# Order of the first loads, filler products and split first pieces in the opening of a two-layer streaming encoder

## The chip, the cores and the metric

The kernel runs on one core of one Trainium2 chip. The metric is the device time of one execution in microseconds (us). Before the change it is 1116.72 us, the median of three runs (1116.68 to 1118.07).

## What is computed

The reference is two layers of an encoder over 256 prompt tokens and 32 sample tokens with the same weights. Only the opening of the first layer matters here:

```python
mod = jax.nn.silu(c) @ w_mod + b_mod
shift1, scale1, gate1, shift2, scale2, gate2 = [m[:, None, :] for m in jnp.split(mod, 6, axis=-1)]
h = rms_norm(x, g1) * (1 + scale1) + shift1
(a_q, a_k, a_v, a_qi, a_ki, a_w, b_u, b_v, c_q, ...) = split_cols(h @ w_in)
```

All of it is float32. The first 2048 columns of `w_mod` (shift1, scale1) are needed before the first product with `w_in` can be finished; x is 1024 x 288, the two groups of tokens side by side.

## The kernel before

**Weights.** All projection weights arrive as pieces of 128 x 1024 floats (512 KB), one piece for one output tile of 128 rows. A piece is loaded into one of four slots of `raw` by SP's queue (`load_piece`), ScalarE (ACT) copies it rounded to fp32r into `whi` (`high(q)`, which signals hi_ready), and GpSimd (POOL) subtracts, `wlo = raw - whi` (`low(slot, q)`, L598, which signals lo_ready). TensorE (PE) then makes three products for each of the 8 row blocks k: whi with the high part of the input, whi with its low part, wlo with its high part: 24 matmuls to a tile (`product`, L701 to L703). A slot of `raw` is loaded again when lo_ready has counted its old piece, and a slot of `whi` is written again when piece_done says that PE is through with the old tile. RING is 4, AHEAD is 3.

**The opening.** The modulation is a vector product. Its weights are 16 pieces `first[0..15]`, 512 KB each; pieces 8 to 15 give scale1, pieces 0 to 7 shift1. SP issues, in this order: c, x, the early constants, the vectors `mvec`, `first[8..15]`, `first[0..4]`, piece 0 of the stream (L496), `first[5..7]`, pieces 1 to 3 (piece 2 as two half transfers, L507), the late constants (L521, 1238 KB), `fg` (L522); then, once the modulation is there (mod_ready), `vec`, `wsp`, `lfp` (L526 to L528); then piece 4 when lo_ready has counted piece 0, piece 5 after piece 1, a pair of later modulation pieces (`mraw`, 1024 KB), piece 6 after piece 2, and so on. PE takes `first` in pairs n: `mod_quad` (L655) is eight matmuls of 512 columns for two pieces, in four column strips. It takes pairs 4 to 7 into bank 0, then `mod_turn` (L664), which turns the sums from rows to columns after VectorE (DVE) has copied them (L1654), then pairs 0 to 3 into bank 1 and a second `mod_turn`. `sum_squares` (L671) is one float32 product of 288 columns with the matrix of ones, which the trace shows as two matmuls.

**The first products.** The six first tiles (NI = 6, q = 0 to 5) are not taken with the normalised h but with u = x * (g1 * (1 + scale1)), whose high part `oh` and low part `ol` need only the scale half; the shift enters as two more columns of `oh` and `ol` (the gap), so PE works on 290 columns. When shift1 is there (L1661, mod_ready), ACT writes the gap of `oh` (L1302, first_gap) and POOL that of `ol` (L633); only then may tile 0 start (first_gap 2). DVE's `scale_tile` (L1753, L1756) multiplies the finished tile by the root factor in PSUM, ACT's `take_scaled` (L1294) puts it into `proj` and frees the bank. Tiles alternate between banks 0 and 1, so tile 3 waits until tile 1 is taken. Between the tiles DVE makes the normalised h by blocks k (`normed`, IN_CHUNKS says which k behind which tile), ACT rounds it to `hh` (`norm_high`, L1287) and POOL makes `hl` (`norm_low`, L616). Tile 6 (q = 6) is the first that takes `hh` and `hl` (L739 to L741); each of its eight terms waits for hl_ready of its own k.

**Order on the in-order engines, layer 0.** ACT: `high(0)`, `high(1)`, wait for mod_ready, the gap, `high(2)` to `high(4)`, then for each t of the six tiles `take_scaled(t)`, `high(t + 5)` (to t = 3), `norm_high` of its chunk. POOL: `low` 0, wait for first_gap, the gap, `low` 1 and 2, then `low` 3, 4, 5, hl 0, `low` 6, hl 1 to 3, `low` 7, hl 4 to 7, then `low` 8 and on. DVE: waits for the late constants (consts_loaded) before `scale_tile(0)`; behind tile 3 it rotates the index key (`rotate(0)`, L1792 to L1794), behind tile 5 `rotate(1)` (L1796 to L1798), `spread_key`, `rotate(2)`, the mask of `wsp` (L1996), the small weights (L1991, L1992), for which PE's L1056 waits. Behind tile 3 PE has the swaps (L760, L763), whose first one waits for the late constants on PE. One such swap is a float32 product of 288 columns. Behind tile 5 it has L1044, behind tile 6 L1048, behind tile 7 `index_dots` (L774) and L1056.

## Time and profile before

| | us |
|---|---|
| median of three runs | 1116.72 |
| the profiled execution | 1117.62 |
| its span | 1115.7 |
| PE busy in the span | 1085.5 (97%) |
| POOL busy | 698.9 (63%) |
| ACT busy | 596.5 (53%) |
| DVE busy | 558.7 (50%) |

The span is the time from the first to the last instruction of the core; the execution's own time lies 1.9 us above it. All times of the rows below are microseconds from the span's start. PE's share is high because its busy time counts overlapping matmuls; whether PE stands still at a place is read from the idle time in square brackets in its timeline and from the chain of waits. PEclk is the clock that TensorE was granted, as a share of 2.4 GHz: 0.5 is 1.2 GHz. A row of a timeline that ends in xN merges N instructions.

### The profile page before, as it was taken

To read this page: it belongs to the slowest core of one execution; us is meant where nothing else is said; L and a number is where in the kernel's file an instruction comes from. 1 tells how busy PE (TensorE), PEld (TensorE's weight loads), DVE (VectorE), ACT (ScalarE), POOL (GpSimd) and SP (SyncE) were. 2 spreads that over 40 slices of the span, in tenths; PEclk is the share of its full clock that TensorE was granted. 3 is DMA by queue.
4 is the path that set the end of the run, shared out by engine and by line. 5 is a ranking of instruction groups with operands and counts; after the bars stand their busy time and mean duration, and the time that the engine had idled before them with its cause. 6 is when DMAs were issued, how large, how long until landed. Compare 5 with 4: busy or idle time off the path is not lost.

```text
span 1115.7 us, 23003 instructions
## 1 busy us (share of the span) xinstructions
PE 1085.5 (97%) x8264; PEld 990.9 (89%) x8264; DVE 558.7 (50%) x1337; ACT 596.5 (53%) x1114; POOL 698.9 (63%) x319
## 2 busy tenths in 40 slices
PE   4999999999999999999999999999999999999996
PEld 0787888887999999999998788878999999999996
DVE  4557514556257755453247562445636785555212
ACT  3464545445446766555456444554554676555542
POOL 0865544545467887778877454444656788777882
PEclk9799999999999999999999999999999999999999
DMA  9955655757654354545566555574644435444542
GB/s 358 352 177 199 233 203 192 285 165 257 219 185 159 138 188 153 174 162 176 170 212 251 204 206 213 203 247 165 202 121 135 166 135 188 154 178 157 185 162 77
DMA packets 85695, 214.97 MB, mean 193 GB/s; under 512 B 13336, under 2 KB 33376, under 8 KB 85360
## 3 DMA queue, kind: packets, MB, share of 16 engines
q1 hardware_dynamic: 85616, 213.88, 55.0%
q8 instruction: 54, 0.88, 0.3%
q14 instruction: 25, 0.20, 0.1%
HBM read 208.80 MB, written 5.05 MB: 192 GB/s over the span
## 4 chain that ended last, share of the span: by engine, by line
PE 89%; DVE 5%; DMA 2%; ACT 2%; SPq 1%; issue 1%; DVEq 0%; POOL 0%; ACTq 0%
PE ps L739 11%; PE ps L715 11%; PE ps L711 11%; PE ps L712 11%; PE ps L740 10%; PE ps L741 10%; PE ps L655 4%; PE ps L701 3%; PE ps L703 3%; PE ps L702 3%; PE ps L1151 2%; DMA first<-mod_first 1%; PE ps L649 1%; DVE hup L1717 1%; DMA raw<-stream 1%; SPq L489 1%
## 5 line engine op out<-in xcount | busy, mean ns | idle before, releaser
L598 POOL TENSOR_TENSOR wlo<-raw,whi 128x1024 fp32r<-128x1024 f32 x282 | 674.7, 2397 | 392.4 <-ACT whi L1245 334.5
L1245 ACT ACTIVATE whi<-raw 128x1024 fp32r<-128x1024 f32 x202 | 211.3, 1053 | 91.7 <-PE ps L715 59.9
L739 PE MATMUL ps<-hh,whi 128*128 128x288 f32 x816 | 249.3, 306 | 0.8 <-ACT gb L1328 0.6
L740 PE MATMUL ps<-hl,whi 128*128 128x288 f32 x816 | 241.8, 296 | 0.0
L741 PE MATMUL ps<-hh,wlo 128*128 128x288 f32 x816 | 241.3, 296 | 0.0
L739 PEld LDWEIGHTS ps<-hh,whi 128*128 128x128 f32 x816 | 153.7, 188 | 38.5 <-issue 34.6
L712 PE MATMUL ps<-ol,whi 128*128 128x290 f32 x576 | 156.9, 297 | 0.0
L711 PE MATMUL ps<-oh,whi 128*128 128x290 f32 x576 | 156.7, 297 | 0.0
L740 PEld LDWEIGHTS ps<-hl,whi 128*128 128x128 f32 x816 | 153.9, 189 | 0.0
L741 PEld LDWEIGHTS ps<-hh,wlo 128*128 128x128 f32 x816 | 153.8, 188 | 0.0
L711 PEld LDWEIGHTS ps<-oh,whi 128*128 128x128 f32 x576 | 108.9, 189 | 0.0
L712 PEld LDWEIGHTS ps<-ol,whi 128*128 128x128 f32 x576 | 108.7, 189 | 0.0
L1553 ACT ACTIVATE conv<-ps,vec 128x290 f32<-128x290 f32 x88 | 52.2, 594 | 96.2 <-DVE ps L2152 96.2
L1328 ACT ACTIVATE gb<-ps,vec 128x288 f32<-128x288 f32 x64 | 32.1, 502 | 131.8 <-PE ps L741 131.8
L711 PE MATMUL ps<-fah,whi 128*128 128x290 f32 x352 | 95.9, 297 | 0.0
L712 PE MATMUL ps<-fal,whi 128*128 128x290 f32 x352 | 95.8, 297 | 0.0
L715 PE MATMUL ps<-oh,wlo 128*128 128x290 f32 x576 | 90.0, 299 | 0.0
L2154 DVE SCALAR_TENSOR_TENSOR conv<-ps,vec,conv 128x290 f32<-128x290 f32 x88 | 45.7, 519 | 80.0 <-ACT tail L1557 80.0
L1252 ACT ACTIVATE whi<-raw 128x1024 fp32r<-128x1024 f32 x80 | 84.7, 1059 | 0.0
L715 PEld LDWEIGHTS ps<-oh,wlo 128*128 128x128 f32 x576 | 82.2, 189 | 0.0
L701 PE MATMUL ps<-oh,whi 128*128 128x288 f32 (+1 forms) x224 | 68.1, 304 | 1.1 <-POOL ol L633 1.1
L703 PE MATMUL ps<-oh,wlo 128*128 128x288 f32 (+1 forms) x224 | 67.8, 302 | 0.0
(281 smaller groups left out, 1920.3 us busy)
## 6 DMA issues: line engine op xcount, KB each, us to landing
raw<-stream SPq DMA_DIRECT2D x228, 512.0 KB, 4.3
mraw<-stream SPq DMA_DIRECT2D x40, 1024.0 KB
raw<-stream SPq DMA_DIRECT2D x88, 128.0 KB, 4.9
raw<-stream SPq DMA_DIRECT2D x24, 384.0 KB, 5.3
first<-mod_first SPq DMA_DIRECT2D x16, 512.0 KB, 11.4
raw<-stream SPq DMA_DIRECT2D x28, 256.0 KB, 5.2
o_proj<-proj SPq DMA_DIRECT2D x12, 288.0 KB
kvk<-keys_t SPq DMA_DIRECT2D x6, 512.0 KB, 4.1
```

The costliest lines, as they stand in the source:

```text
L598: nc.gpsimd.tensor_tensor(wlo[:, slot, :], raw[:, slot, :], whi[:, slot, :].bitcast(F32), ALU.subtract).then_inc(lo_ready, 1)
L701: mm(out, whi[:, slot, a:b], high, start=(i == 0 and wcols[2]), stop=False)
L703: last = mm(out, wlo[:, slot, a:b], high, start=False, stop=(i == n - 1 and wcols[3]))
L711: mm(out, whi[:, slot, i * P:(i + 1) * P], high, start=(i == 0 and first), stop=False)
L712: mm(out, whi[:, slot, i * P:(i + 1) * P], low, start=False, stop=False)
L715: last = mm(out, wlo[:, slot, i * P:(i + 1) * P], high, start=False, stop=(i == len(terms) - 1 and final))
L739: mm(out, whi[:, slot, w], high, start=(i == 0), stop=False)
L740: mm(out, whi[:, slot, w], low, start=False, stop=False)
L741: last = mm(out, wlo[:, slot, w], high, start=False, stop=(i == len(terms) - 1))
L1245: A(whi[:, slot, :], raw[:, slot, :], ACT.Copy).then_inc(hi_ready, 1)
L1252: A(whi[:, slot, :], raw[:, slot, :], ACT.Copy).then_inc(hi_ready, 1)
L1553: A(conv[:, u, :], ps[:, bank, 2:2 + CC], ACT.Identity, scale=vec[:, at(V_CONV + 2 * 2 * FT + g * FT)], bias=vec[:, at(V_CB + g * FT)])
```

## The change

On SP's queue piece 0 is issued behind all of `first` (the shift half comes first) and not between `first[4]` and `first[5]`. PE gets `keep_awake(n)`: n float32 products of 288 columns with the matrix of ones into bank 3, whose result nobody reads; they stand behind pairs 6 and 7 of the scale half (2 and 1 of them), behind its turn (2), behind pairs 0 to 3 (2, 2, 2, 1) and behind the second turn (1), 13 in all. For tiles 0, 1 and 2 of layer 0 PE waits only for whi (hi_ready), makes the 16 products with whi, then waits for lo_ready and makes the 8 with wlo (`highs_first`). POOL no longer takes piece 0 ahead of the gap: gap first, then `low` 0 to 2. ACT splits one piece ahead of the gap instead of two and makes `high(0)` to `high(3)` before the first `take_scaled`, and `high(t + 4)` behind each (to t = 4). DVE no longer waits for the late constants at the start of the layer but ahead of `rotate(0)`.

```diff
--- before.py
+++ after.py
@@ -492,9 +492,7 @@
             sp.dma_start(cst[:, 0:EARLY_CONST], consts[:, 0:EARLY_CONST]).then_inc(start_loaded, 16)
             sp.dma_start(mvec[:], mod_vecs[:, 0:DEPTH * NMV]).then_inc(start_loaded, 16)
             load_first(MOD_A // 2, MOD_A)
-            load_first(0, 5)
-            sp.dma_start(raw[:, 0, :], stream[0, 0]).then_inc(raw_loaded[0], 16)
-            load_first(5, MOD_A // 2)
+            load_first(0, MOD_A // 2)
             for l in range(DEPTH):
                 def load_piece(q):
                     slot = slot_for(l, q)
@@ -515,7 +513,7 @@
                             w = stream[l, tile[1] if tile[0] == "piece" else NMOD + NIN + KT * BRANCHES[tile[1]] + tile[2]]
                             sp.dma_start(o, w[:, a * P:e * P]).then_inc(raw_loaded[slot], 16)
 
-                for q in range(1 - l, RING + RING * l):
+                for q in range(RING + RING * l):
                     load_piece(q)
                 if l == 0:
                     sp.dma_start(cst[:, EARLY_CONST:], consts[:, EARLY_CONST:]).then_inc(consts_loaded, 16)
@@ -628,11 +626,10 @@
 
 
                 if l == 0:
-                    low(slot_for(0, 0), 0)
                     pool.wait_ge(first_gap, 1)
                     nc.gpsimd.tensor_tensor(ol[:, :, TP:TP + 2], mod[:, 0:KT, :], oh[:, :, TP:TP + 2].bitcast(F32),
                                             ALU.subtract).then_inc(first_gap, 1)
-                    lows(1, AHEAD)
+                    lows(0, AHEAD)
                 q = lows_and_norm(Q_IN + AHEAD, 1, ((3, 0, 1), (1, 1, 4), (1, 4, KT)))
                 lows(q, S_UP + AHEAD)
                 q = lows_and_norm(S_UP + AHEAD, 2, ((2, 0, UP_CHUNKS[1][1]), (1, UP_CHUNKS[1][1], KT)))
@@ -671,6 +668,11 @@
                 mm(ps[:, 7, 0:T], cst[:, C_ONE:C_ONE + P], work[:, 0, :], start=True, stop=True).then_inc(sums_ready, 1)
 
             pe.wait_ge(c_sig, 1)
+            def keep_awake(n):
+
+                for _ in range(n):
+                    mm(ps[:, 3, 0:T], cst[:, C_ONE:C_ONE + P], x[:, 0, :], start=True, stop=True)
+
             half = MOD_A_PAIRS // 2
             for bank, pairs in enumerate((range(half, MOD_A_PAIRS), range(half))):
                 for i, n in enumerate(pairs):
@@ -679,7 +681,10 @@
                         sum_squares(0, 1)
                     pe.wait_ge(first_loaded[n], 16 * 2)
                     mod_quad(bank, i // 2, i % 2, [first[:, 2 * n + c, :] for c in range(2)])
+                    if bank or i >= 2:
+                        keep_awake(1 if i == 3 else 2)
                 mod_turn(bank, half // 2, bank + 1)
+                keep_awake(1 if bank else 2)
             for l in range(DEPTH):
                 def mod_pair(n):
 
@@ -726,6 +731,17 @@
                     product(out, slot, (1, 0, True, False), u_terms[n][0:4], ul_ready, (n - 2) * KT)
                     sum_squares(l, n)
                     return product(out, slot, (1, 0, False, True), u_terms[n][4:KT], ul_ready, (n - 2) * KT + 4)
+
+                def highs_first(out, q, terms):
+
+                    slot = slot_for(l, q)
+                    for i, (k, high, low) in enumerate(terms):
+                        mm(out, whi[:, slot, k * P:(k + 1) * P], high, start=(i == 0), stop=False)
+                        mm(out, whi[:, slot, k * P:(k + 1) * P], low, start=False, stop=False)
+                    pe.wait_ge(lo_ready, upto(l, lo_ready, q + 1))
+                    for i, (k, high, low) in enumerate(terms):
+                        last = mm(out, wlo[:, slot, k * P:(k + 1) * P], high, start=False, stop=(i == KT - 1))
+                    return last
 
                 def mixer_tile(n, out, terms, ready=None):
 
@@ -1020,13 +1036,18 @@
                         continue
                     t = slot_of(tile)
                     if q < NI:
-                        pe.wait_ge(lo_ready, upto(l, lo_ready, q + 1))
+                        if l or q >= AHEAD:
+                            pe.wait_ge(lo_ready, upto(l, lo_ready, q + 1))
+                        else:
+                            pe.wait_ge(hi_ready, upto(l, hi_ready, q + 1))
                         pe.wait_ge(bank_free[q % 2], taken(l, q // 2))
                         o = ps[:, q % 2, 0:CC]
                         if l == 0 and t == 0:
                             pe.wait_ge(ul_ready, upto(0, ul_ready, 0))
                             pe.wait_ge(first_gap, 2)
-                        if l and t == 0:
+                        if l == 0 and q < AHEAD:
+                            i = highs_first(o, q, u_terms[1])
+                        elif t == 0:
                             i = first_tile(o, slot_for(l, q), 1)
                         else:
                             i = product(o, slot_for(l, q), (1, 0, True, True), u_terms[1])
@@ -1297,10 +1318,9 @@
 
                 if l == 0:
                     high(0)
-                    high(1)
                     act.wait_ge(mod_ready, upto(0, mod_ready, 0))
                     A(oh[:, :, TP:TP + 2], mod[:, 0:KT, :], ACT.Copy).then_inc(first_gap, 1)
-                    for q in range(2, AHEAD + 2):
+                    for q in range(1, AHEAD + 1):
                         high(q)
                 else:
                     high(AHEAD)
@@ -1308,8 +1328,8 @@
                     high(AHEAD + 1)
                 for t in range(NI):
                     take_scaled(t)
-                    if t + 2 < NI:
-                        high(AHEAD + t + 2)
+                    if t + 1 + min(l, 1) < NI:
+                        high(AHEAD + t + 1 + min(l, 1))
                     norm_high(1, *IN_CHUNKS[t])
 
                 def take_proj(q, t, bank):
@@ -1801,9 +1821,7 @@
                     dve.wait_ge(ki_turned, upto(l, ki_turned))
                     V.tensor_copy(proj[:, AKI, :], ps[:, 4, 0:T]).then_inc(ki_spread, 1)
 
-                if l == 0:
-                    dve.wait_ge(consts_loaded, 16 * 2)
-                else:
+                if l:
                     dve.wait_ge(rstd_guess, upto(l, rstd_guess, 1))
                     newton(in_order, DM)
                 for t in range(NI):
@@ -1812,6 +1830,8 @@
                         in_order(V.tensor_copy(ps[:, 7, 0:T], rstd[:]))
                     normed(1, *IN_CHUNKS[t])
                     if t == 3:
+                        if l == 0:
+                            dve.wait_ge(consts_loaded, 16 * 2)
                         rotate(0)
                 rotate(1)
                 spread_key()
```

## Rows read from the trace of the kernel before

**Rows 1.** The page's part 4: the chain that ended last, by engine.

```profile
PE 89%; DVE 5%; DMA 2%; ACT 2%; SPq 1%; issue 1%; DVEq 0%; POOL 0%; ACTq 0%
```

**Rows 2.** The chain in order of time, 28 to 72 us: start, us, what.

```profile
14.11 15.31 DMA first<-mod_first
...
32.21 1.88 PE ps L664 x8
34.11 0.38 DVE mod L1661 x4
...
34.81 0.23 POOL ol L633
...
35.18 0.58 PE ps L701
```

**Rows 3.** PE's timeline, 10 to 36 us: start, us, operation [idle before <-releaser].

```profile
15.97 1.07 PE L655 MATMUL ps<-first,cpad 128*32 128x512 f32 x8
...
19.91 1.06 PE L664 MATMUL ps<-sel,mod_rows 128*128 128x4 f32 x8 [0.88 <-DVE mod_rows L1654]
20.89 1.07 PE L655 MATMUL ps<-first,cpad 128*32 128x512 f32 x8
23.08 1.94 PE L655 MATMUL ps<-first,cpad 128*32 128x512 f32 x8 [1.12 <-DMA first<-mod_first]
...
29.46 1.93 PE L655 MATMUL ps<-first,cpad 128*32 128x512 f32 x8 [0.62 <-DMA first<-mod_first]
```

**Rows 4.** Two stretches: length; PE, PEld, DVE, ACT, POOL busy; PEclk, DMA share, GB/s.

```profile
22.00:23.00 1.00, 0.00 (x0) 0.00 (x0) 0.37 (x1) 1.00 (x4) 0.00 (x0) 0.93 1.02 406
...
35.10:39.60 4.50, 4.42 (x18) 4.45 (x19) 0.00 (x0) 1.53 (x2) 4.50 (x2) 0.50 1.00 382
```

**Rows 5.** PE's timeline behind tiles 3 and 5.

```profile
50.96 1.24 PE L763 MATMUL ps<-proj,cst 128*128 128x288 f32 x4
...
62.18 0.29 PE L739 MATMUL ps<-hh,whi 128*128 128x288 f32 x1
```

**Rows 6.** DVE's timeline, 26 to 110 us.

```profile
40.87 0.22 DVE L1753 TENSOR_SCALAR shifts<-ps,cst 128x2 f32<-128x2 f32 x1 [6.38 <-PE ps L703]
...
53.47 2.12 DVE L1793 TENSOR_TENSOR scr<-proj,cst 32x288 f32<-32x288 f32 x1
```

**Rows 7.** POOL's timeline, 26 to 110 us.

```profile
34.99 9.42 POOL L598 TENSOR_TENSOR wlo<-raw,whi 128x1024 fp32r<-128x1024 f32 x4
...
48.45 2.40 POOL L598 TENSOR_TENSOR wlo<-raw,whi 128x1024 fp32r<-128x1024 f32 x1
50.80 2.12 POOL L616 TENSOR_TENSOR hl<-work,hh 128x288 fp32r<-128x288 f32 x3
...
55.20 1.06 POOL L616 TENSOR_TENSOR hl<-work,hh 128x288 fp32r<-128x288 f32 x1
56.98 2.12 POOL L616 TENSOR_TENSOR hl<-work,hh 128x288 fp32r<-128x288 f32 x3 [0.72 <-ACT hh L1287]
59.06 4.96 POOL L598 TENSOR_TENSOR wlo<-raw,whi 128x1024 fp32r<-128x1024 f32 x2
```

**Rows 8.** ACT's timeline, 26 to 110 us.

```profile
47.31 1.06 ACT L1245 ACTIVATE whi<-raw 128x1024 fp32r<-128x1024 f32 x1 [1.13 <-PE ps L703]
```

**Rows 9.** The DMA queue's timeline, 26 to 110 us: when SP issues.

```profile
30.54 0.43 SPq L521 DMA_DIRECT2D cst<-consts  x1
...
35.85 1.87 SPq L516 DMA_DIRECT2D raw<-stream  x2
...
39.71 0.34 SPq L516 DMA_DIRECT2D raw<-stream  x1
```

**Rows 10.** The transfer issued at 39.71 us: size, us to landing.

```profile
raw<-stream SPq DMA_DIRECT2D x1, 512.0 KB, 7.0
```

**Rows 11.** The transfer issued at 30.54 us.

```profile
cst<-consts SPq DMA_DIRECT2D x1, 1238.0 KB, 6.8
```

**Rows 12.** The transfer issued at 35.85 us.

```profile
raw<-stream SPq DMA_DIRECT2D x1, 512.0 KB, 4.6
```

## The prediction

> **What bounds the kernel now.** I read the page first: the chain that ended last is 89% PE and 2% DMA [rows 1]. Over the whole kernel only PE's time counts, so whatever the opening gains or loses is carried to the end undiluted, as long as the later stages wait for nothing that keeps its own time. The change touches layer 0 up to tile 8, so I read the chain in order of time there. Up to 29.4 us it is the transfer of `first[7]` (issued at 14.11, landed 15.31 later), then the last modulation group, the copy, the turn (L664), the addition (L1661), the gap on ACT and POOL, and PE's first product at 35.18 [rows 2]. PE's timeline shows the price of the clock: a group of `mod_quad` takes 1.07 us at 15.97 and 20.89, but 1.94 at 23.08 and 29.46; the turn takes 1.06 at 19.91 and 1.86 at the end [rows 2, 3]. The clock fell to 0.5 late in the stretch from 22 to 23 us, in which PE did nothing, and was 0.5 up to 39.6, though PE was busy from 35.1 on [rows 4]. Tile 0 therefore takes 40.87 - 35.18 = 5.7 us, while tiles 1 and 2 take (47.31 - 40.87) / 2 = 3.2 us each, 0.134 a matmul [rows 2, 6, 8]. DMA is as important: its 16 engines have a share of 0.93 or more and move about 400 GB/s through the opening [rows 4], so landings there are set by what was queued ahead, not by the time of issue.
>
> **The scale half.** Fillers: two swaps, the same float32 product of 288 columns, took 1.24 us as four matmuls [rows 5]. I take 0.6 us a filler at full clock. The pair behind group 6 ends at 15.97 + 1.0 + 1.2 = 18.2, some 0.2 after group 7 ran before. The turn slips from 19.91 to 20.1, its two fillers end at 22.3. The scaling of x on ACT and DVE slips by the same 0.2 and is covered: it is wanted only at 33 us.
> The Trainium skill, page "FP8 and Floating Point Precision", section TensorE Precision Notes, says that true float32 makes four passes through the array; an estimate by that page is 4 x 288 / 2.4 GHz = 0.48 us a filler. By it the ten or so fillers in front of group 3 would take 1.2 us less together, group 3 would again wait for its transfer (below), and PE would be at tile 0 about 0.8 us sooner. I go by the row.
>
> **The shift half.** Group 0 starts at 22.3, and each further one 1.0 + 1.2 = 2.2 us later: 24.5, 26.7, 28.9. Its last transfer now has piece 0 behind it: 512 KB at 406 GB/s [rows 4] is 1.3 us, so `first[7]` lands at 28.1, and the fillers, not DMA, set group 3, 0.8 us late. It ends at 28.9 + 1.07 = 30.0 (31.4 before). The single filler lies under DVE's copy: end of group to turn is 32.21 - 31.39 = 0.8 us [rows 2, 3]. The turn starts at 30.8 and at full clock takes 1.06 and not 1.86: 31.9. From the addition (34.11) to PE's first product (35.18) are 1.07 us [rows 2], with the last filler under them. PE starts tile 0 at 33.0, not 35.18: **2.2 us sooner**.
>
> **Piece 0, highs first.** Piece 0 takes the place of `first[7]` in the queue and lands at 29.4; ACT has it split at 30.5, ahead of the gap. POOL's `low(0)`, which was hidden at 27.9, now stands behind the gap: it starts at 32.8 and takes 2.36 (9.42 / 4 [rows 7]), to 35.1. PE's 16 products with whi take 2.15 and end at 35.1 too, the 8 others at 36.2. So taking the piece off POOL's early slot costs nothing only because of `highs_first`; with the old order it would cost 2.2. At full clock tile 0 ends 4.6 us earlier than 40.87. The same order covers tiles 1 and 2 (`low` ready at 37.5 and 39.9; wanted at 38.4 and 41.6), and tile 3 finds its own at 42.2, wanted at 42.6.
>
> **ACT and the banks.** The pieces split behind evictions now wait for DMA: piece 4 landed at 35.85 + 4.6 = 40.4 [rows 9, 12]. SP issues it behind `low(0)`, at 35.1, behind the same bytes as before, so it can't land much sooner. ACT stands at `high(4)` until 40.4, then hh 0, then takes tile 1 at 41.9 to 42.7, just when PE wants bank 1 for tile 3. I cost it at nothing; the margin is nil, and if it fails tile 3 is late by tenths.
>
> **The constants.** They land at 30.54 + 6.8 = 37.3 [rows 9, 11], 1.1 us after the new end of tile 0; the old wait would have held DVE, ACT and the banks by that. At the rotation (about 49 us) the wait costs nothing, and the swaps on PE (46 us) are later than 37.3 too.
>
> **What is late next.** Tile 6 needs `hl` of every k, which stands in POOL's queue behind `low` 3 to 7, and POOL starts that queue no earlier than before: four pieces from 32.8 where it had four from 34.99 but with one already made. And `low(6)` needs piece 6, issued at 39.71 and landed 7.0 later, at 46.7 [rows 9, 10], again behind a full queue; before, PE was its gate (47.31, [rows 8]). So: split to 47.8, `low(6)` 2.4 [rows 7] to 50.2, hl 1 to 3 in 2.12 [rows 7], `low(7)` 2.36, hl 4 to 7 in 4 x 0.71 [rows 7]: 57.6. To this comes DVE. Its product of two SBUF tensors at 53.47 took 2.12 us, though on 32 partitions, and ended at 55.59, where POOL's work of before had ended at 55.2; hl 4 took 1.06 instead of 0.71 [rows 6, 7]. DVE waits for POOL's running instruction, then POOL's next waits for DVE, 0.4 each time. In the new order rotations 0, 1 and 2 (three such products) fall inside this stretch: 58.8. Without them the last block of tile 6 would be had at 57.6.
> The Trainium skill, page "SBUF — State Buffer", section "SBUF: two separate sides", has it as an exclusive lock: of a VectorE op with two SBUF inputs and a GpSimd op the loser blocks until the other's instruction ends. The rows agree; the sum with this lock gives 3.3 us of gain, without it PE's own 4.5 or so.
> PE itself would be at the last term of tile 6 4.6 us before 62.18 [rows 5], at 57.6. It gets there at 58.9: **3.3 us sooner**. Behind it DVE's chain (rotation, mask, small weights, L1056) starts with tile 5's end, 4.5 sooner, and is not the bound; `low(8)`, from 59.06 [rows 7] to about 58.9, is wanted at 65. Later transfers follow the engines.
>
> **Sum.** The profiled execution, 1117.62 (span 1115.7), would be 1114.3. The median of the runs is 0.9 below it: **1113.4 us**. About 0.2%, 2.2 us, is what a measurement can tell from no change.
>
> **Rivals.**
> (a) PE alone decides, POOL and piece 6 come early enough: 4.5 us, 1112.2. For it: small slips in the stretch above sum up from many rows. Against it: DMA is full until then.
> (b) The clock falls once more around the second turn, which moves few columns. For it: it fell after a turn (19.91) and a group (20.89 to 21.96) [rows 3, 4], and the stretch from 30 to 33 has just two single fillers. Then tile 0 costs up to 2.5 more: PE's gain is 2.1, POOL's lag is covered, time 1114.6. It may also be partly cold: 2.8 us, 1113.9.
> The Trainium skill, page "TensorE: Matmul & The Clock Gate", section "What's actually happening", adds that the number of slow matmuls varies from run to run of one kernel; that is why (b) keeps a real chance. No row here shows it.
> (c) Slower: the fillers don't hold the clock in the shift half. At half clock a group and a pair cost 1.93 + 2.4 = 4.3 us, not 2.2. Group 3 starts at 35.2, ends 37.1, its filler (1.2) outlasts the copy, and tile 0 starts near 41.3, 6.1 late: 1122.8. It decides once group and pair together take over 3.7 us ((4.6 / 3) + 2.2). Against it: the clock held from 16 to 22 us with less work than now, and PE would have no idle time over 0.3 us between 16 and 30.
> (d) The change does not do what it says: `high(4)` or piece 6 lands later than before, since SP's issues wait for POOL (`low(1)` ends 0.2 later than before) and DMA has no slack. Each microsecond is lost from 3.3; with 1.5 lost, 1114.9.
>
> **Chances.** Forecast 0.45, (a) 0.17, (b) 0.2, (c) 0.06, (d) 0.12. Faster by over 0.2% (below 1114.5): forecast, (a), most of (b), little of (d): 0.79. Within: 0.15. Slower: 0.06. The range leaves out (c) and the ends: 1111.7 (PE's 4.6, and 0.4, half of what the fillers overrun the last transfer of the shift half) to 1115.2 (1.5 us of gain).
>
> **What would show it.** PEclk 1.0 from 16 us through tile 0; groups of 1.07 with a start-to-start of 2.2; PE's first product at 33.0 and tile 0 over by 36.2; POOL at `low(6)` from 47.8; PE idle by about 1 us, in pieces, within tile 6, released by POOL's hl; L739's last term at 58.9. I am wrong if the clock falls, if PE waits for bank 1 by more than 0.5 us, or if tile 6 has no wait.

## The result and the profile after

The changed kernel took 1114.95 us (median of 9 runs, 1113.26 to 1120.04), the kernel before 1117.63 (9 runs beside it, 1116.68 to 1118.10). The ratio is 0.9983 [0.9975, 0.9991]: 1.9 us less, with 1.0 and 2.8 as the ends. The medians lie further apart, by 2.7 us; the ratio goes by all the runs, and two of the nine took 1119.10 and 1120.04. The forecast was 1113.4 and 3.3 us less. Timed again later, beside other runs of the kernel before, the changed kernel had ratios of 0.9976 [0.9964, 0.9987] and 0.9973 [0.9962, 0.9984] (7 runs each). So the three ratios put the gain between 1.9 and 3.0 us, close to the bound of 0.2%; the first comparison falls on the side of "no change that can be told", to which I had given 0.15, and its interval excludes the forecast's 3.3 us, which those of the two later ones hold.

The profiled execution (the first trace, from here on) does not show this. It took 1113.26, the fastest of its nine, with a span of 1111.5: 4.2 us less than before where 3.3 were forecast. What follows reads this execution first, since the forecast was made on one; why it is not typical is the matter of the experiments.

The page of the changed kernel: part 4, the chain that ended last.

```profile
PE 72%; issue 11%; POOL 8%; DVE 4%; DMA 2%; ACT 2%; SPq 1%; POOLq 0%; DVEq 0%; ACTq 0%
```

POOL has come into it, as [rows 1] did not have it: where PE does not wait, the chain runs in part through POOL. PE's timeline of the changed kernel (start, us, operation, xcount, [idle before <-releaser]):

```profile
10.41 1.94 PE L652 MATMUL ps<-first,cpad 128*32 128x512 f32 x8 [10.41 <-DMA first<-mod_first]
12.88 1.75 PE L652 MATMUL ps<-first,cpad 128*32 128x512 f32 x8 [0.54 <-DMA first<-mod_first]
...
15.44 1.06 PE L652 MATMUL ps<-first,cpad 128*32 128x512 f32 x8
16.44 1.24 PE L674 MATMUL ps<-x,cst 128*128 128x288 f32 x4
...
26.34 1.06 PE L652 MATMUL ps<-first,cpad 128*32 128x512 f32 x8
27.34 1.24 PE L674 MATMUL ps<-x,cst 128*128 128x288 f32 x4
28.50 1.07 PE L652 MATMUL ps<-first,cpad 128*32 128x512 f32 x8
29.50 0.75 PE L674 MATMUL ps<-x,cst 128*128 128x288 f32 x2
30.38 1.05 PE L661 MATMUL ps<-sel,mod_rows 128*128 128x4 f32 x8
...
32.55 0.37 PE L739 MATMUL ps<-oh,whi 128*128 128x290 f32 x1 [0.52 <-POOL ol L630]
...
34.81 1.34 PE L743 MATMUL ps<-oh,wlo 128*128 128x290 f32 x8
...
43.46 0.37 PE L706 MATMUL ps<-oh,whi 128*128 128x290 f32 x1 [0.83 <-ACT proj L1315]
```

Against [rows 3]: a group with its fillers is 2.2 us from start to start, as forecast, no group behind 18.0 waits for a transfer, and the last turn takes 1.05. PE begins tile 0 at 32.55 (forecast 33.0; 35.18 in [rows 2]), POOL's `low(0)` is there in time for the last eight products at 34.81, and DVE takes tile 0 at 36.19 (forecast 36.2; 40.87 in [rows 6]). The clock does not fall before the end: the two stretches of [rows 4] and one ahead of them, changed kernel (same columns):

```profile
10.00:16.00 6.00, 4.93 (x26) 0.89 (x26) 2.33 (x5) 0.55 (x2) 0.00 (x0) 1.00 1.03 410
```

```profile
22.00:23.00 1.00, 1.00 (x9) 0.16 (x8) 0.32 (x1) 1.00 (x4) 0.00 (x0) 1.00 1.04 414
35.10:39.60 4.50, 4.50 (x35) 4.50 (x35) 2.41 (x9) 1.78 (x3) 4.50 (x3) 1.00 0.98 383
```

The first of these rows must be read with care. Its PEclk is 1.00, though the first group there took 1.94 us, as those of the kernel before do where PEclk is 0.50 (from 23 to 39 us). The record of the granted clock does not show the slow start in any of the traces, so when the clock rises is read below from the durations: 1.93 or 1.94 us for a group at half speed, 1.06 or 1.07 at full speed.

Then comes the first miss: at 43.46 PE has waited 0.83 us for ACT, the stop that I had "costed at nothing". ACT's timeline of the changed kernel:

```profile
41.20 1.06 ACT L1266 ACTIVATE whi<-raw 128x1024 fp32r<-128x1024 f32 x1 [3.48 <-DMA raw<-stream]
42.17 0.42 ACT L1308 ACTIVATE hh<-work 128x288 fp32r<-128x288 f32 x1
42.50 0.82 ACT L1315 ACTIVATE proj<-ps,shifts,cst 128x256 f32<-128x256 f32 x2
```

and the DMA queue's, with the transfer that SP issued at 34.78 below it (size, us to landing):

```profile
31.68 0.43 SPq L519 DMA_DIRECT2D cst<-consts  x1
...
34.78 2.69 SPq L514 DMA_DIRECT2D raw<-stream  x2
```

```profile
raw<-stream SPq DMA_DIRECT2D x1, 512.0 KB, 6.4
```

Piece 4 was issued at 34.78 (forecast 35.1), but took 6.4 us, not the 4.6 of [rows 12]: the constants ahead of it were issued at 31.68, 1.1 later than in [rows 9], and their 1238 KB lie in front. It landed at 41.2, 0.8 after my 40.4. That the later constants are the reason is argued; no run moves them alone. PE thus came to the end of tile 6 3.5 us sooner and not 4.6. POOL and DVE of the changed kernel, in two fences:

```profile
42.34 4.74 POOL L596 TENSOR_TENSOR wlo<-raw,whi 128x1024 fp32r<-128x1024 f32 x2 [0.51 <-ACT whi L1266]
47.04 0.80 POOL L614 TENSOR_TENSOR hl<-work,hh 128x288 fp32r<-128x288 f32 x1
47.80 2.38 POOL L596 TENSOR_TENSOR wlo<-raw,whi 128x1024 fp32r<-128x1024 f32 x1
50.15 2.32 POOL L614 TENSOR_TENSOR hl<-work,hh 128x288 fp32r<-128x288 f32 x3
52.43 2.40 POOL L596 TENSOR_TENSOR wlo<-raw,whi 128x1024 fp32r<-128x1024 f32 x1
54.79 3.12 POOL L614 TENSOR_TENSOR hl<-work,hh 128x288 fp32r<-128x288 f32 x4
```

```profile
49.98 0.51 DVE L1813 TENSOR_TENSOR scr<-proj,cst 32x288 f32<-32x288 f32 x1
...
56.14 0.45 DVE L1817 TENSOR_TENSOR scr<-proj,cst 128x288 f32<-128x288 f32 x1
...
57.73 0.50 DVE L1817 TENSOR_TENSOR scr<-proj,cst 128x288 f32<-128x288 f32 x1
```

`low(6)` starts at 47.80, the forecast to the hundredth, and POOL's last `hl` ends at 57.9 (forecast 57.6 without DVE's insertions, 58.8 with them). DVE's three products took 0.51, 0.45 and 0.50, not 2.12 as in [rows 6]: here they slipped in between POOL's instructions. PE's last term of tile 6 and the first later modulation pair (`ps<-mraw`), changed kernel, and that pair in the kernel before:

```profile
58.67 0.30 PE L755 MATMUL ps<-hh,whi 128*128 128x288 f32 x1
...
63.79 1.07 PE L652 MATMUL ps<-mraw,cpad 128*32 128x512 f32 x8
```

```profile
67.79 1.07 PE L655 MATMUL ps<-mraw,cpad 128*32 128x512 f32 x8
```

The last term started at 58.67 with no wait for `hl` at all. So the forecast's 58.9 was nearly met by two errors that cancel, a wait at bank 1 that I had left out and a lag of POOL that I had put 1 us too long. What sets tile 6 here is PE alone, as rival (a) had it, less the wait at bank 1. Behind tile 6 another 0.5 is gained, as DVE's products there are short: the first later modulation pair comes 4.0 us sooner than before.

### The profile page after: what moved, and what is told of

It is laid out like the page before. It is cut to its first block, busy times and chain, and to the rows that moved or that the text cites. A ratio compares the mean times of both kernels' runs of the same rounds, so it can differ in the third digit from the quotient of the medians.

```text
span 1111.5 us, 23055 instructions
## 1 busy us (share of the span) xinstructions
PE 1086.6 (98%) x8290; PEld 991.6 (89%) x8290; DVE 554.5 (50%) x1337; ACT 596.6 (54%) x1114; POOL 699.3 (63%) x319
## 4 chain that ended last, share of the span: by engine, by line
PE 72%; issue 11%; POOL 8%; DVE 4%; DMA 2%; ACT 2%; SPq 1%; POOLq 0%; DVEq 0%; ACTq 0%
PE ps L720 11%; PE ps L716 11%; PE ps L717 11%; PE ps L755 8%; PE ps L756 7%; POOL wlo L596 7%; PE ps L757 7%; PE ps L652 2%; PE ps L708 2%; PE ps L707 2%; PE ps L706 2%; PE ps L1172 2%; DMA raw<-stream 1%; DVE hup L1737 1%; DMA first<-mod_first 1%
## 5 line engine op out<-in xcount | busy, mean ns | idle before, releaser
L755 PEld LDWEIGHTS ps<-hh,whi 128*128 128x128 f32 x816 | 153.7, 188 | 38.6 <-issue 35.5
L716 PEld LDWEIGHTS ps<-fah,whi 128*128 128x128 f32 x352 | 66.6, 189 | 0.0
L717 PEld LDWEIGHTS ps<-fal,whi 128*128 128x128 f32 x352 | 66.6, 189 | 0.0
```

Source lines behind the costliest of these rows:

```text
L716: mm(out, whi[:, slot, i * P:(i + 1) * P], high, start=(i == 0 and first), stop=False)
L717: mm(out, whi[:, slot, i * P:(i + 1) * P], low, start=False, stop=False)
L755: mm(out, whi[:, slot, w], high, start=(i == 0), stop=False)
```

## The experiments

Times are medians, with the range and number of runs; ratios are against runs of the kernel before on the same chip (its medians: 1117.76, 1117.44, 1117.45 and 1117.64 in the four groups). Edits are to the changed kernel unless said otherwise.

### First group: how far do two executions differ, and what are the fillers worth?

**again** is the changed kernel once more. 1115.37 us (1113.38 to 1117.21, 7), 0.9976.

> The changed kernel itself once more, for its spread beside the two others on one chip and for a second trace. Theory A: runs from 1113.3 to 1120, the slow ones with the lower mean clock; if the traced run is a slow one it shows groups of 1.93 us with fillers of 1.17 each behind them and PE's first product at 34 us or later. Theory B: the same spread, but a slow trace shows PE waiting at bank 1 or for hl, with groups of 1.07 us.

**nofill** takes the fillers away. 1114.52 (1113.53 to 1119.25, 7), 0.9970 [0.9958, 0.9981].

```diff
                     mod_quad(bank, i // 2, i % 2, [first[:, 2 * n + c, :] for c in range(2)])
-                    if bank or i >= 2:
-                        keep_awake(1 if i == 3 else 2)
                 mod_turn(bank, half // 2, bank + 1)
-                keep_awake(1 if bank else 2)
```

> The changed kernel without its 13 filler products, all else kept. Theory A (the changed kernel's executions spread because the clock rises or falls at another moment in each, and at half clock the fillers stand in front of the modulation groups: 1.93 + 2 x 1.2 = 4.3 us a group, longer than the 2.6 us in which two pieces land): without fillers the groups follow their transfers at either clock, so the spread is that of the kernel before (1.5 us or less) and no run lies over 1119. Last group from 28.15 to 30.1, turn at half clock to 32.8, tile 0 from 33.8 at half clock to about 39.5: 1 to 2 us faster than the kernel before (1115.5 to 1116.5). Theory B (the spread comes from the transfers: piece 0 late, ACT held at piece 4): the spread stays 5 us or more.

**fillonly** is the kernel before with `keep_awake` at these same places, and nothing else of the change. 1118.39 (1116.27 to 1121.26, 11), 1.0006 [0.9996, 1.0016].

> The kernel before plus the 13 fillers only, all orders as before. In its best runs tile 0 starts at 33.4 and takes 3.2 us, but DVE waits for the late constants to 37.6 and ACT takes tile 0 only behind piece 4 (landed 40.4, split 41.5), so tile 2 waits for bank 0 to 42.3: gain 1.5 to 2.5 us, half of what the whole change gives in its best runs. Theory A: some runs 2 to 6 us above the best. Theory B: spread 1.5 us or less, since the order of loads is that of before.

**early5** puts five products of the constant tile ahead of the first group. 1114.26 (1113.42 to 1115.33, 7), 0.9972.

```diff
             pe.wait_ge(c_sig, 1)
+            for _ in range(5):
+                mm(ps[:, 3, 0:T], cpad[:, 0:P], cpad[:, 0:T], start=True, stop=True)
```

> The changed kernel plus five float32 products of 288 columns out of the padded c (bank 3, result unread) ahead of the first group, from 4.4 us to about 10.3 us, where PE stands idle. Theory A: PE has been busy for almost 6 us when the first group comes, so the clock is up in every run before the fillers between the groups begin: median 1113.0 to 1113.6, spread under 1.5 us, no run over 1115. Theory B: the spread stays as in the changed kernel (runs from 1113 to 1120), median near 1115.

Theory A, the clock alone, does not hold in these runs: nofill has one at 1119.25, and early5 is no better than 1114.26, with two runs above 1115. fillonly gives nothing where 1.5 to 2.5 us were expected.

The traced execution of again took 1114.92. PE's timeline of again:

```profile
13.03 1.93 PE L652 MATMUL ps<-first,cpad 128*32 128x512 f32 x8 [0.55 <-DMA first<-mod_first]
...
16.15 1.56 PE L652 MATMUL ps<-first,cpad 128*32 128x512 f32 x8
17.64 1.24 PE L674 MATMUL ps<-x,cst 128*128 128x288 f32 x4
...
33.35 0.37 PE L739 MATMUL ps<-oh,whi 128*128 128x290 f32 x1 [0.51 <-POOL ol L630]
```

The first group starts 0.13 us later than in the first trace (10.54), but by the durations the clock rises within the third group and not within the second: 1.93 is the half-speed duration, 1.56 is mixed, 1.06 full. Tile 0 is 0.8 later. The other traced executions with the changed order of loads, groups and fillers line up in the same way:

| execution | first group of 1.06 or 1.07 us starts at | PE's first product of tile 0 |
|---|---|---|
| early5_gap (below) | 10.46 | 32.68 |
| combined2 (below) | 10.65 | 32.88 |
| the first trace | 15.44 | 32.55 |
| again2 | 15.57 | 32.68 |
| oldconst | 18.56 | 33.10 |
| provoke | 18.63 | 33.16 |
| gap | 18.64 | 33.17 |
| again | 18.81 | 33.35 |
| gap2 | 19.16 | 33.70 |
| actorder | 19.78 | 34.31 |
| actorder2 | 19.78 | 34.32 |

In gap2 the very first group came 0.8 us later than in the others, at 11.30, so its row is not the clock's alone. The first two rows have the five early products of early5: a clock that is up before 15 us brings tile 0 no further forward.

Without the fillers a late rise costs nothing so long as groups wait for transfers ([rows 3] has 1.12 and 0.62 of idle time in front of groups): in nofill and nofill_gap the third group took 1.38 and 1.07 us, and the shift half began at 21.04 and 21.11. With the fillers the row has no wait for a transfer behind 18 us, so what the early groups lose stays lost.

fillonly shows what the fillers give to the old order. Its traced execution was the fastest of its eleven. Its clock stays up and tile 0 starts at 33.89, but at tile 2 PE waits. PE's timeline of fillonly:

```profile
43.36 0.37 PE L709 MATMUL ps<-oh,whi 128*128 128x290 f32 x1 [2.78 <-ACT proj L1302]
```

ACT's taking of tile 0 still stands behind the constants and the two extra pieces there. The gain at tile 0 is given back. nofill has the change without fillers, and as good a time: its traced groups wait 1.12, 0.97 and 0.63 us for transfers in the shift half, the clock is at half from 23.6 to 37.3, and tile 0 starts at 34.05. But its traced execution took 1119.25, the highest of its seven, and for another reason. DVE of nofill:

```profile
51.71 6.34 DVE L1810 TENSOR_TENSOR scr<-proj,cst 32x288 f32<-32x288 f32 x1
...
62.68 2.06 DVE L1814 TENSOR_TENSOR scr<-proj,cst 128x288 f32<-128x288 f32 x1
```

and POOL of nofill:

```profile
51.08 2.15 POOL L614 TENSOR_TENSOR hl<-work,hh 128x288 fp32r<-128x288 f32 x3
53.15 2.43 POOL L596 TENSOR_TENSOR wlo<-raw,whi 128x1024 fp32r<-128x1024 f32 x1
55.50 2.25 POOL L614 TENSOR_TENSOR hl<-work,hh 128x288 fp32r<-128x288 f32 x3
61.32 0.77 POOL L614 TENSOR_TENSOR hl<-work,hh 128x288 fp32r<-128x288 f32 x1 [3.58 <-ACT hh L1305]
```

DVE's product of two SBUF tensors took 6.34 us instead of 0.5. It ended at 58.05, 0.3 us after POOL's coming to a stop, after POOL had put seven instructions through. PE stood behind it for 1.69, the clock fell at 61.2, and the first later pair came 35.5 us after tile 0, against 31.2. "0.4 each time" was too small here by a factor of more than ten.

### Second group: is DVE's product held off by POOL's queue?

**gap** makes POOL stop and wait for DVE at two points of layer 0, which leaves the rotations a free port. 1114.16 (1112.74 to 1116.59, 9), 0.9971.

```diff
                     for pieces, a, b in steps:
+                        if l == 0 and n == 1 and a == 4:
+                            pool.wait_ge(roped, upto(l, roped, 1))
                         lows(q, q + pieces)
...
+                if l == 0:
+                    pool.wait_ge(roped, upto(l, roped, 3))
                 lows(q, S_UP + AHEAD)
```

> The changed kernel with two waits on POOL in layer 0: ahead of low 7 for the end of rotation 0, ahead of low 8 for the end of rotation 2. Theory C (the runs 3 to 7 us above the best are those in which DVE's product of two SBUF tensors, rotation 0, does not get between POOL's back-to-back instructions, as in the trace without fillers, where it took 6.3 us instead of 0.5): POOL now stops for it at 52.4 us at the latest, so no run lies above 1116, and the best stay at 1113.3 to 1113.6, since in them rotation 0 is over by 51 and low 8, 0.9 us later, is wanted only at 65. Theory A (clock alone): the spread stays, with single runs of 1117 to 1120.

**provoke** moves DVE's rotation 0 by one wait, to just behind POOL's second `hl`. 1114.16 (1112.01 to 1120.06, 7), 0.9964.

```diff
                             dve.wait_ge(consts_loaded, 16 * 2)
+                            dve.wait_ge(hl_ready, upto(0, hl_ready, 2))
                         rotate(0)
```

> The changed kernel with one more wait on DVE: rotation 0 starts only when POOL has made hl 1, so its product of two SBUF tensors always comes into POOL's back-to-back stretch (hl 2, hl 3, low 7, hl 4 and on). Theory C: the product takes 2 to 6 us instead of 0.5, tile 6 and DVE's next take come as much later, median 1115 to 1119 with a spread of 3 us or more. Theory A: the wait itself costs 1.2 us on DVE, which has 1.0 of slack there: 0 to 0.5 us slower than the changed kernel.

**nofill_gap** is nofill with gap's waits: 1115.51 (1113.70 to 1116.38, 12), 0.9980 [0.9971, 0.9988]. **early5_gap** is early5 with them: 1113.25 (1112.28 to 1117.71, 12), 0.9967 [0.9958, 0.9977].

> The changed kernel without its 13 fillers and with the same two waits on POOL. If the fillers are worth what the prediction gave them (clock up at tile 0), its median lies 1.5 to 2 us above that of the run with the waits and the fillers (tile 0 over at about 39.0 and not 36.2, of which POOL's lag hides about 1). If the fillers buy nothing, because in other executions the clock comes up later with them than in the traced one, the two medians are within 0.5 us. Theory C: no run above 1117.5.

> The changed kernel with the five products ahead of the first group and the two waits on POOL. If the clock's rise (spread of some 2 us) and the port (single runs 3 us and more above) are the two causes, both are gone: median 1113.3 to 1114.0, all runs within 1.5 us. If a third cause is at work, the spread is 2 us or more.

The traced execution of provoke lost. Its DVE:

```profile
51.42 5.75 DVE L1813 TENSOR_TENSOR scr<-proj,cst 32x288 f32<-32x288 f32 x1
```

and its PE:

```profile
57.70 1.11 PE L1065 MATMUL ps<-proj,cst 32*128 32x288 f32 x2 [2.64 <-DVE proj L1814]
```

The product ended at 57.17 and POOL had come to its stop at 56.9. PE waited 2.64 us, the clock was at half from 58.0 to 64.8, and the run took 1120.06. The other six runs of the same kernel took 1112.01 to 1114.54, with a mean granted clock of 0.998 against 0.994. I read this so: the same instructions in the same order either slip through or are held off for as long as POOL has work, and the price of being held off, with the half clock behind it, is 4 to 5 us (from tile 0 to the first later pair 35.5 in nofill and 36.5 in provoke, 31.5 in nofill_gap and 31.2 in the first trace). That the product slipped through in provoke's six other runs is read from their times, as only the slow one has a trace. The two runs of the changed kernel at 1119.10 and 1120.04 have no trace either, and their granted clock (0.996 and 0.995) is also that of five runs at 1114.23 to 1115.79, so for them this is argued. Counted over the kernels whose first product can be held off in this way (the changed kernel's 23 runs, nofill, early5, provoke, oldconst, actorder2), 5 of 61 runs are above 1119; of the 49 with POOL's waits (gap, nofill_gap, early5_gap, gap2, combined2) none is. Left out of both are fillonly, nohf, actorder and combined, whose medians are higher (1116.61 to 1118.39), so that 1119 sets nothing apart. If the waits did nothing, five to none would still come about once in twenty such counts, and the bound of 1119 was chosen with the runs in view: the count supports the two traces and proves nothing alone. The highest of the 49, 1117.71, has no trace and stays open. Gap's highest, 1116.59, and provoke's median, no higher than gap's, were not expected either.

The Trainium skill, page "SBUF — State Buffer", section "SBUF: two separate sides", calls the shared port an exclusive lock: whichever starts first has it for the whole instruction. The traces agree as far as they go (provoke's product ended 0.27 us behind POOL's last instruction of the stretch and not before), and they go further: five POOL instructions began ahead of the waiting product in provoke and six in nofill, where I had let it win at the first.

With the waits in both, gap against nofill_gap leaves the fillers' own worth: 1115.51 - 1114.16 = 1.3 us, at the edge of what can be told (ratios 0.9971 [0.9961, 0.9981] and 0.9980 [0.9971, 0.9988], which overlap).

### Third group: the other parts of the change

**nohf** keeps everything but the order "highs first": tiles 0 to 2 use `product` as tile 3 does. 1118.37 (1115.94 to 1120.11, 10), 1.0004 [0.9994, 1.0013].

```diff
-                        if l or q >= AHEAD:
-                            pe.wait_ge(lo_ready, upto(l, lo_ready, q + 1))
-                        else:
-                            pe.wait_ge(hi_ready, upto(l, hi_ready, q + 1))
+                        pe.wait_ge(lo_ready, upto(l, lo_ready, q + 1))
...
-                        if l == 0 and q < AHEAD:
-                            i = highs_first(o, q, u_terms[1])
-                        elif t == 0:
+                        if l and t == 0:
```

> The changed kernel with the old order of products in tiles 0 to 2 (each waits for its wlo). Tile 0 starts 2.2 us later, behind low 0, and ends 1.9 to 2.0 later; 0.8 of it lies under ACT's stop at piece 4, so tile 3 and the first later modulation pair come 1.1 to 1.3 us later than in the changed kernel at an equal start of the gap. If POOL's lag decides instead, less than 0.5.

PE's timeline of nohf:

```profile
36.88 0.61 PE L706 MATMUL ps<-oh,whi 128*128 128x290 f32 x1 [2.74 <-POOL wlo L596]
```

The wait of 2.74 us is the 0.52 of the first trace and the 2.2 of the forecast, and from within it on, 36.5 to 39.9 us, PE's clock is at half. That part was not expected: 1.1 to 1.3 us were, and the median is 3.4 above the changed kernel's first one. The whole gain is gone, so with `low(0)` moved behind the gap it hangs on the order of the products. No run has that order alone on the kernel before. The traced execution is the slowest of its ten.

**oldconst** puts DVE's wait for the constants back to its old place, ahead of tile 0. 1115.06 (1113.34 to 1119.24, 10), 0.9983 [0.9972, 0.9993].

```diff
-                if l:
+                if l == 0:
+                    dve.wait_ge(consts_loaded, 16 * 2)
+                else:
```

> The changed kernel with DVE's wait for the late constants at its old place, ahead of tile 0. They land at about 38.5 (issued at 31.7, 6.8 to landing), tile 0 is over at 36.2: DVE starts 2.3 us late, tile 2 waits for bank 0 by 0.8, which the wait at tile 3 then no longer adds: 0 to 0.3 us at the first later modulation pair, no difference in the median that can be measured. If DVE is the tighter engine: 1 us or more.

In its trace DVE starts on tile 0 at 38.44 and not at 36.19, PE waits 0.16 us for ACT at tile 2, and tile 3, at 43.53, no longer waits. I had costed this wait at 1.1 us of delay for DVE, ACT and the banks; two banks cover all but a tenth or two of it.

**actorder** makes ACT take each tile before it splits the next piece: every piece from 4 on stands one place later. 1118.19 (1116.37 to 1119.93, 11), 1.0004 [0.9995, 1.0014]. **combined** is actorder with early5, three more such products behind the first groups, and POOL's waits in both layers: 1116.61 (1114.35 to 1118.71, 11), 0.9990 [0.9981, 0.9999].

```diff
                     take_scaled(t)
-                    if t + 1 + min(l, 1) < NI:
-                        high(AHEAD + t + 1 + min(l, 1))
+                    if l and t + 2 < NI:
+                        high(AHEAD + t + 2)
+                    elif l == 0 and t:
+                        high(AHEAD + t)
```

> The changed kernel with one edit in ACT's order of layer 0: piece 4 is split behind the taking of tile 1 and not of tile 0, and each later piece one tile later. Theory (the 0.83 us that PE stands still ahead of tile 3 is ACT held at piece 4, which lands at 34.78 + 6.4 = 41.2): tile 1 is taken at 40.1 to 40.9, tile 3 starts at 42.6 to 42.8 with no wait, and the first later modulation pair (63.8 in the traced changed kernel, with the clock up at 14 us) comes 0.7 to 0.8 us sooner at an equal start of tile 0; median 0.5 to 0.8 below the changed kernel's 1115.0. Rival (as predicted: hl of k = 4 to 7 sets tile 6): the time comes back as a wait in tile 6, no gain at the first modulation pair.

> Together: the changed kernel, ACT's order as above, five products ahead of the first group, two behind it and one behind the second (out of the padded c), and POOL's waits for the rotations in both layers. If the three causes (clock's rise, port, ACT at piece 4) add up: median 1112.5 to 1113.3, range within 1.5 us, no run over 1114.5. If a cause remains, single runs of 1115 to 1118.

The wait at bank 1 was gone, but at tile 6 PE's timeline of actorder shows the next one:

```profile
59.28 0.40 PE L755 MATMUL ps<-hh,whi 128*128 128x288 f32 x1 [0.94 <-POOL hl L614]
60.91 0.40 PE L755 MATMUL ps<-hh,whi 128*128 128x288 f32 x1 [0.32 <-POOL hl L614]
62.01 0.40 PE L755 MATMUL ps<-hh,whi 128*128 128x288 f32 x1 [0.43 <-POOL hl L614]
```

Piece 6 is split at 49.10 instead of 46.31, POOL's `low(6)` with it, and the `hl` behind it come late by 1.7 us in three places; the clock falls behind them (63.4) and the first later pair is at 68.73. This is the bound that the forecast had named, POOL's `hl` at tile 6. It does not hold the changed kernel, but it has under a microsecond in hand (57.9 against the last term at 58.67).

combined was expected at 1112.5 to 1113.3. Its trace has the same three waits, 1.02, 0.30 and 0.44 us. It also shows what rival (b) had described: the clock was at half from 33.9 to 37.3, behind the second turn and its filler, and most of the first 16 products of tile 0 took 0.24 or 0.25 us from start to start and not 0.134. Its group 3 had waited 0.82 for a transfer. So combined's loss is not that of ACT's order alone.

### Fourth group: only piece 4 moved, and the parts that helped put together

**actorder2** moves piece 4 alone behind the taking of tile 1. 1114.87 (1113.52 to 1116.75, 7), 0.9976 [0.9964, 0.9987].

```diff
+                    elif l == 0 and t == 1:
+                        high(AHEAD + 1)
+                    if l == 0 and 0 < t < NI - 1:
+                        high(AHEAD + t + 1)
```

> The changed kernel, with only piece 4 split behind the taking of tile 1; pieces 5 to 8 keep their places (the other order had put piece 6 behind the taking of tile 3, at 49.1 instead of 46.3, and PE then waited 1.7 us in tile 6 for hl). If ACT's stop at piece 4 is what holds tile 3: no wait for bank 1, tile 3 at once behind tile 2, and at an equal start of tile 0 the first later modulation pair 0.5 to 0.8 us sooner (31.2 to 31.3 us behind the start of tile 0, 0.8 less); at most 0.5 of it may come back as a wait for hl in tile 6. If POOL's lag decides: the same 31.2 us as in the changed kernel.

**gap2** has POOL's two waits in both layers: 1114.09 (1113.00 to 1115.72, 11), 0.9971. **again2** is the changed kernel: 1113.80 (1112.72 to 1116.18, 7), 0.9973. **combined2** is early5, actorder2 and gap2 in one: 1112.56 (1112.20 to 1113.92, 5), 0.9959 [0.9945, 0.9972].

> The changed kernel with POOL's two waits for the rotations in both layers. In layer 0 as before (no run of 3 us and more above the median). In layer 1 the products of two SBUF tensors take 0.45 us instead of 1.4 to 2.2 and the rest of the kernel behind the first later modulation pair is 1046.3 us instead of 1047.7: median 1.0 to 1.5 us below the run with the waits in layer 0 alone (1114.2). If the 1046.3 seen in the combined kernel was chance: no difference.

> The changed kernel once more beside the three others on one chip, and a third trace of it. By the two theories: median 1114 to 1115.5, runs spread over 3 us or more; in the trace the first product of tile 0 is later by half of what the clock's rise is later than 14.2 us (0.8 for 2.5), and every tenth of it is found again at the first later modulation pair, plus 4 us or more if rotation 0's product took 5 us or more.

> The changed kernel with the five early products, piece 4 behind the taking of tile 1, and POOL's waits in both layers. If clock, port and piece 4 are the causes and add up: median 1111.5 to 1112.8, no run above 1115. If POOL's lag takes back what the other two give: 1113 or more.

In actorder2 no PE row waits for ACT before tile 6, and the swaps come 13.3 us after the first product of tile 0 against 14.3. But at tile 6 PE's timeline of actorder2 has

```profile
59.65 0.40 PE L755 MATMUL ps<-hh,whi 128*128 128x288 f32 x1 [0.31 <-POOL hl L614]
60.75 0.40 PE L755 MATMUL ps<-hh,whi 128*128 128x288 f32 x1 [0.44 <-POOL hl L614]
```

and its DVE product of rotation 0 took 1.92: the tile is sooner, POOL is not, and three quarters of the microsecond goes into the next wait. In gap2 the three products of layer 1 took 0.43, 0.45 and 0.45 us, against 2.12, 2.15 and 1.43 in the first trace, and no median shows it (gap2 1114.09, gap 1114.16). combined2 has PE busy from 4.46 us. Its PE timeline:

```profile
4.46 4.31 PE L676 MATMUL ps<-cpad 128*128 128x288 f32 x10 [4.46 <-DVE cpad L1660]
10.65 1.07 PE L656 MATMUL ps<-first,cpad 128*32 128x512 f32 x8 [1.89 <-DMA first<-mod_first]
```

so all its groups run at full clock. It has the lowest median, 5.1 us below the kernel before, as expected (1111.5 to 1112.8). Against the changed kernel it is 0.0014 below on the same chip, and the intervals overlap. Its five runs lie within 1.7 us, the changed kernel's 23 within 7.3, but five runs are too few to call the spread gone. early5 alone is no sure means: in its trace PE stood still for 1.5 us behind the first group, and the next took 1.63 and its successors 1.33 and 1.51 for what takes 0.75 and 1.06, as the clock had fallen in between.

## Why the prediction was wrong, step by step

- **The failed step: "I take 0.6 us a filler at full clock", with groups and fillers back to back from 15.97, and "0.4 each time" for DVE's products.** Both took one trace's row as the price in all executions. The single prices were right for an execution whose clock is up by 15 us and whose products slip through. Two more terms missed, the wait at bank 1 and POOL's lag, and the level stood on a third, the anchor; all are taken in turn.
- **The clock's rise.** The runs put in its place: the first full-speed group of the traces with no early products starts between 15.4 and 19.8 us, and tile 0 between 32.55 and 34.32, against the forecast's 33.0. At the late end that is 1.3 of the 2.2 us that the forecast wins there. For the median it is little: again, which took 1114.92, has tile 0 at 33.35. The runs without traces say nothing on it. They do get slower with a lower mean granted clock (1113.75 for the 8 of the changed kernel's 23 runs at 0.998, 1114.38 for the 8 at 0.997, 1115.45 for the 7 at 0.995 or 0.996), but the slow start is not in that record: in the first trace the 0.998 comes from the last microseconds alone, which have 0.62 from 1105 on. The Trainium skill, page "TensorE: Matmul & The Clock Gate", section "What's actually happening", which I had cited for rival (b), says that the number of slow matmuls differs from run to run, and the traces agree: not quite two groups ran at half speed in the first trace, three and part of a pair of fillers in actorder2. I had put the variation into rival (b), as a fall at the second turn; that fall came in one trace, combined's, and in no other with the fillers.
- **"0.4 each time"** was a mean made from one row. In layer 0 the three products took 0.44 to 2.7 us in sixteen of the eighteen traces, mostly 0.5 in the changed kernel's, and the first one 5.75 or 6.34 in two, then with 4 to 5 us on the end. If this is what happened to the two runs at 1119.10 and 1120.04, it is the larger part of the miss in the ratio: the mean of the other seven is 3.2 us below that of the kernel before, of all nine 2.0. How often it happens is known only roughly.
- **ACT at piece 4, "costed at nothing"**: 0.83 us in the trace, 0.7 in again, 0.6 in again2. I had left the constants' issue where it was; it went 1.1 later, ahead of the piece. By the forecast's own signs (a wait at bank 1 of over 0.5 us, and no wait in tile 6) it was wrong here. But actorder2 shows that taking it away gives back little.
- **"What is late next"** failed too: the right place, mis-sized. POOL's last `hl` was 0.9 earlier than my 58.8 and held nobody, so the mechanism that the 3.3 us rested on was absent; that the first later pair still came 3.4 to 4.1 us sooner in the three traces of the changed kernel is luck as far as the forecast goes. actorder, combined and actorder2 made it the bound by 0.8 to 1.8 us.
- **Right:** the transfers (no group but the first few waits), group and pair at 2.2, the hidden `low(0)` and that it needs `highs_first` (nohf), `low(6)` at 47.8, the constants out of the way. Rival (c) did not come: with no fillers at all (nofill, nofill_gap) the clock was at half in the shift half and the kernel still not slower than before. The fillers' own worth is about 1.3 us by the medians, and not the gain as a whole.
- **The anchor:** the three runs shown had a median of 1116.72, nine runs one of 1117.63. My 0.9 between profiled execution and median was chance. It is the largest part of the miss in the level, 0.9 of 1.55 us: without it the forecast would have been 1114.3, and the median missed it by 0.65.

**Behind 64 us** the forecast carried the gain to the end undiluted. From the first later pair to the end, before and the first trace take 1047.9 and 1047.7, but again takes 1048.7 and again2 1047.2. The difference between the first trace and again is one wait, PE's for ACT in layer 1. It is shown here for the kernel before, the first trace and again:

```profile
791.13 0.71 PE L893 MATMUL ps<-proj 64*128 64x128 f32 x8 [0.16 <-ACT vt L1344]
```

```profile
787.09 0.71 PE L909 MATMUL ps<-proj 64*128 64x128 f32 x8 [0.47 <-ACT vt L1364]
```

```profile
788.47 0.71 PE L909 MATMUL ps<-proj 64*128 64x128 f32 x8 [1.64 <-ACT vt L1364]
```

ACT had stood for a piece of the stream until 789.28, 785.24 and 786.62. In again2 the wait is 0.88. In oldconst it is 1.39, the clock is at half from 788.3 to 791.8 behind it, and the mean granted clock is 0.995. So part of what the opening wins can be lost here. Whether PE's earlier coming makes the wait longer is not shown: nohf and provoke come later than the kernel before and wait 1.62 and 1.18.

Open is what decides which engine gets the port at a boundary. Both long products began while POOL was at the first three `hl`; in the changed kernel's traces the product began 0.2 us ahead of the end of `low(6)` and ended 0.3 behind it. But the products of nohf (54.43, 0.44 us) and nofill_gap (50.89, 0.87 us) also began beside an `hl` and went through. Open too are the 1117.71 of early5_gap and what makes the piece in layer 1 late; the stretch behind the first later pair took 1046.3 to 1049.1 us in the traces, and no experiment was made on it.

## What to carry to other kernels

In this kernel the idle time in front of a transfer also absorbed what varied upstream; whoever fills such time with work should price the filling with the clock's rise early and late, from several executions, not from the one that was traced. A DVE operation with two SBUF inputs beside a POOL queue without gaps took 0.5 us or some 6 here: a wait for POOL at that point cost nothing that the medians show. When a wait is taken away, look at the next queue first: the wait at bank 1, taken from ACT in actorder and actorder2, came back as one for POOL. And a difference of 0.2% needs more than three runs: three put the median of the kernel before 0.9 us too low.

## What was not expected of the hardware

- DVE's 32-partition product of two SBUF tensors: 0.51 us or 5.75 (provoke) and 6.34 (nofill) for the same instruction. The order of POOL's instructions around it is the same in all three traces; where in it the product began is not.
- The moment of the clock's rise, by the durations, after the same start of work (first group at 10.41 to 10.54 us): within the second group in the first trace and in again2, within the fillers behind the third in actorder2, some 5 us later.
- The granted clock reads 1.00 from 10 to 16 us in every trace but early5's, with groups of 1.93 us at half speed in that stretch in most of them: the record shows no slow start.
- The clock fell in early5 at 13.4 us, in the group behind 1.50 us of idle time, and did not in early5_gap and combined2, which had 1.50 and 1.49 us there. Of the early products early5's took 5.17 us, the others' 4.42 and 4.31.
